# Attention in groups of three score steps, with expansions in the score banks and two accumulator banks

### What is the reference?

```python
q = (rmsnorm(c_q, q_norm_g) @ w_uq).reshape(B, S, 16, 192)      # 128 plain + 64 rotated
kv = (rmsnorm(c_kv, kv_norm_g) @ w_ukv).reshape(B, S, 16, 256)  # 128 keys + 128 values
s = einsum('bhqd,bhkd->bhqk', q, k) * 192 ** -0.5
p = softmax(where(key_pos <= q_pos, s, -1e30))
o = einsum('bhqk,bhkd->bhqd', p, v)
```

### Which lines change?

Score steps are issued three at a time: step g uses the banks 2(g mod 3) and the one after it, so scores take banks 0 to 5. The values of the first two steps of a group follow directly behind the next group's scores; all expansions and turns come ahead of the values of the third step, and they use score banks, after the exponential that reads them, and are emptied before the next scores write there. Passes alternate between the accumulator banks 6 and 7. The rotation of the queries becomes an item of its own in the order of VectorE, behind the masks. Query parts and the row order of the last row are moved, and the parts run 126 instead of 117 blocks ahead. At the start of the stage 15 units are expanded in the banks 4, 7, 0 and 6, the first scores are issued ahead of the last tile of latents, ScalarE also empties value units, and two table activations move by two tiles.

```diff
+GROUP = 3
+N_FIRST = 15
+FIRST_BANKS = (4, 7, 0, 6)
...
-             first(3), before(3, 0) + before(3, 1), own(3, range(1, 7)), before(3, 2)]
+             first(3), before(3, 0), own(3, range(1, 7)), before(3, 1) + before(3, 2)]
...
+        self.groups = [self.steps[i:i + GROUP] for i in range(0, len(self.steps), GROUP)]
+        self.unit, self.units, self.order = {}, [], []
+        self.in_bank = {b: None for b in range(8)}
+        self.exp_of = {}
...
-        if key[0] in ("qn", "qr") or key[0] == "k" and key[2] < 6:
+        if key[0] in ("qn", "qr") or key[0] == "k" and key[2] < 6 or len(self.units) < N_FIRST:
             by = "act"
-        u = dict(id=key, by=by, no=len(self.units) + 1, bank=(4, 5, 7)[self.spin % 3])
-        self.spin += 1
-        u["before"] = self.in_bank[u["bank"]]
-        self.in_bank[u["bank"]] = u
+        if self.spots is None:
+            bank = FIRST_BANKS[len(self.units) % len(FIRST_BANKS)]
+        else:
+            bank = self.spots.pop(0)
+        u = dict(id=key, by=by, no=len(self.units) + 1, bank=bank, before=self.in_bank[bank], exp=self.exp_of.get(bank, 0))
+        self.in_bank[bank] = u
...
+    def scores(self, q):
+
+        self.order.append(("qk", q, dict(self.in_bank)))
+        for st in self.groups[q]:
+            for b in (2 * (st["g"] % 3), 2 * (st["g"] % 3) + 1):
+                self.in_bank[b], self.exp_of[b] = None, st["g"] + 1
+
     def parts(self):
         out = []
         for hd in range(NHEAD):
             two = lambda *key: [(key, 0), (key, 1)]
-            tile = lambda t: two("k", hd, t) + two("v", hd, t)
-            out += two("qn", hd, 0) + two("qr", hd, 0)
-            for t in range(8):
-                out += tile(t)
-            out += two("qn", hd, 1) + two("qr", hd, 1)
-            for t in range(8, 16):
-                out += tile(t)
+            out += two("qn", hd, 0) + two("qr", hd, 0) + two("k", hd, 0)
+            for t in range(1, 16):
+                if t != 7:
+                    out += two("k", hd, t)
+                if t == 6:
+                    out += two("k", hd, 7) + two("qn", hd, 1) + two("qr", hd, 1)
+                out += two("v", hd, t - 1)
+            out += two("v", hd, 15)
...
-            return min(len(parts), int((x + 117) * 72 / 260))
-
-        while done < due(-1):
+            return min(len(parts), int((x + 126) * 72 / 260))
+
+        self.spots = None
+        while done < 2 * N_FIRST:
             self.put(parts[done])
             done += 1
-            if done == 12:
-                self.order.append(("tail15",))
+        self.scores(0)
+        self.order.append(("tail15",))
+        self.tail_after = [self.in_bank[6], self.in_bank[7]]
+        self.first_out = {0: self.in_bank[6], 1: self.in_bank[7]}
+        self.spots = [1, 2, 3]
+        turning = []
+        while done < 2 * N_FIRST + 6:
+            self.put(parts[done])
+            if parts[done][0][0] == "qr" and done % 2:
+                turning.append(self.unit[parts[done][0]])
+            done += 1
         turns = []
-        self.order.append(("qk", 0))
-        n_groups = len(self.steps) // 2
-        for q in range(n_groups):
-            pr = (self.steps[2 * q], self.steps[2 * q + 1])
-            if q + 1 < n_groups:
-                self.order.append(("qk", q + 1))
+        for q, pr in enumerate(self.groups):
+            if q + 1 < len(self.groups):
+                self.scores(q + 1)
             for st in pr:
                 runs = []
                 for u in st["es"]:
@@ -321,30 +345,43 @@
                 if runs:
                     self.mask_no[st["g"]] = len(self.mask_no) + 1
                     self.order.append(("min", st))
-            for st in pr:
+            self.order += [("rot", u) for u in turning]
+            turning = []
+            for n, st in enumerate(pr):
                 g = st["g"]
                 hd = st["es"][0]["hd"]
                 i = g - self.first_step[hd]
+                if n == len(pr) - 1:
+                    goal = due(g)
+                    goal += (goal - done) % 2
+                    count = (goal - done) // 2 + len(turns)
+                    self.spots = [0, 2, 4][:count] if count < 4 else [0, 2, 1, 3, 0, 2, 1, 3][:count - 2] + [4, 5]
+                    while done < goal:
+                        self.put(parts[done])
+                        if parts[done][0][0] == "qr" and done % 2:
+                            turning.append(self.unit[parts[done][0]])
+                        done += 1
+                    if done == len(parts) and not self.last_exp:
+                        self.last_exp = len(self.units)
+                    for P_ in turns:
+                        self.order.append(("turn", self.new_unit("turn", P_)))
+                    turns = []
...
+                self.order.append(("pv", st, cut if early else 0, n_es))
+                if ends and not early:
+                    self.order.append(("fin", st["es"][-1], True))
+                    turns.append(st["es"][-1]["P"])
...
-            return ps[:, 2 * (st["g"] % 2) + u["o"] // 4, u["o"] % 4 * 128:(u["o"] % 4 + u["n"]) * 128]
+            return ps[:, 2 * (st["g"] % 3) + u["o"] // 4, u["o"] % 4 * 128:(u["o"] % 4 + u["n"]) * 128]
...
-        def scores(q):
-            pr = (HP.steps[2 * q], HP.steps[2 * q + 1])
-            h.wait_ge(s["exp"], 2 * q)
-            h.wait_ge(s["ck_a"], 2 * NU)
-            h.wait_ge(s["ck_v"], 2 * NU)
-            h.wait_ge(s["kp"], NT)
+        def scores(q, held):
+            pr = HP.groups[q]
+            if q == 0:
+                h.wait_ge(s["raw"], n_lat(NU))
+                h.wait_ge(s["kp"], NT - 1)
+                h.wait_ge(s["krs"], 1)
+            else:
+                h.wait_ge(s["exp"], GROUP * q)
+                h.wait_ge(s["kp"], NT)
...
+                for r in range(2):
+                    if held[2 * (st["g"] % 3) + r] is not None:
+                        out_of_unit(held[2 * (st["g"] % 3) + r])
...
+                bank = 6 + u["P"] % 2
                 if u["begins"]:
-                    if u["P"]:
-                        h.wait_ge(s["on"], u["P"])
+                    if u["P"] >= 2:
+                        h.wait_ge(s["on"], u["P"] - 1)
                     else:
-                        h.wait_ge(s["ck_a"], 2 * NU - 2)
+                        out_of_unit(HP.first_out[u["P"]])
+                        h.wait_ge(s["ck_a" if u["P"] == 0 else "ck_v"], 2 * NU)
...
+                for u in HP.tail_after:
+                    out_of_unit(u)
+                h.wait_ge(s["exp"], 1)
+                tail(NU - 1, (6, 7, 0))
             elif it[0] == "qk":
-                scores(it[1])
+                scores(it[1], it[2])
...
         def exps(q):
-            for st in (HP.steps[2 * q], HP.steps[2 * q + 1]):
-                g, sb_ = st["g"], 2 * (st["g"] % 2)
+            for st in HP.groups[q]:
+                g, sb_ = st["g"], 2 * (st["g"] % 3)
                 h.wait_ge(s["qk"], g + 1)
                 if g >= 4:
                     h.wait_ge(s["pv"], g - 3)
-                else:
+                if g == 0 or g == 3:
+                    h.wait_ge(s["cn"], NU)
+                elif g == 2:
+                    h.wait_ge(s["kpc"], 6)
+                    h.wait_ge(s["kpw"], 3)
+                elif g == 7:
                     h.wait_ge(s["kpc"], 8)
                     h.wait_ge(s["kpw"], 6)
-                e.activation(out=pT[g % 4], in_=ps[:, sb_:sb_ + 2, :], func=AF.Exp).then_inc(s["exp"], 1)
-
+                e.activation(out=pT_of(g), in_=ps[:, sb_:sb_ + 2, :], func=AF.Exp).then_inc(s["exp"], 1)
...
+            elif it[0] == "rot":
+                rotate(it[1])
```

More of the change, by code:

```diff
@@ L337, in walk @@
                     turns.append(st["es"][cut - 1]["P"])
[L338 to L347, removed]
+                if g == len(self.steps) - 1:
+                    self.zb_after = [self.in_bank[4], self.in_bank[5]]
+                    self.order.append(("zb", range(8)))
+                self.order.append(("pv", st, cut if early else 0, n_es))
+                if ends and not early:
+                    self.order.append(("fin", st["es"][-1], True))
+                    turns.append(st["es"][-1]["P"])
                 if hd == 0 and 4 <= i < 12:
@@ L354, in walk @@
                         self.order.append(("own", k))
[L355 to L361, removed]
         self.order += [("zb", range(8, 12)), ("zb", range(12, 16))]
-        while self.spin % 3 != 2:
-            self.spin += 1
+        self.spots = [7]
         for P_ in turns:
@@ L377, in __init__ @@
         self.held = {b: ("exp", len(HP.steps)) for b in range(4)}
-        self.held.update({6: ("on", 4 * NHEAD), 7: ("dve_out", HP.dve_n)})
+        for b in range(4):
+            if HP.in_bank[b] is not None:
+                self.held[b] = (HP.in_bank[b]["by"] + "_out", HP.in_bank[b]["out"])
+        self.held.update({6: ("on", 4 * NHEAD - 1), 7: ("dve_out", HP.dve_n)})
```

(112 more changed lines are left out.)

33 lines of the change are left out of this document (19 added, 14 removed).

### What did one profiled run look like?

The page is one execution under the profiler, slowest core; times in us unless marked ns, Lnnn a source line. Parts: engine busy times, 40 slices in busy tenths (PEclk is TensorE's granted clock), DMA queues, the critical chain, the costliest instruction groups (busy, mean ns, idle before and its releaser), DMA issues.

```text
span 3176.6 us, 62651 instructions; the slowest of 8 cores (3127.6 to 3176.6 us)
## 1 busy us (share of the span) xinstructions
PE 3069.5 (97%) x25760; PEld 1829.1 (58%) x25760; DVE 1037.1 (33%) x1866; ACT 1032.7 (33%) x1265; POOL 526.3 (17%) x689
## 2 busy tenths in 40 slices
PE   7999999999999999999989999999999999999999
PEld 4555567777777777777755545444444444444444
DVE  5443353434434434433340004226042111111114
ACT  5655544445444454444431112112110000000012
POOL 1000032333322332232211110000000000000010
PEclk9988999999999999999978999999999999999999
DMA  8875400000100000000076785355444444444485
GB/s 145 133 119 93 77 4 8 22 9 22 22 15 9 8 9 8 8 9 9 2 146 113 128 145 80 54 86 93 79 77 69 75 79 75 77 76 78 75 166 172
DMA packets 50537, 212.20 MB, mean 67 GB/s; under 512 B 5970, under 2 KB 6226, under 8 KB 46930
## 3 DMA queue, kind: packets, MB, share of 16 engines
q0 software_dynamic: 42192, 178.21, 33.8%
q1 hardware_dynamic: 8066, 29.99, 3.3%
HBM read 377.98 MB, written 8.39 MB: 122 GB/s over the span
## 4 chain that ended last, share of the span: by engine, by line
PE 92%; DVE 3%; issue 2%; ACT 1%; DMA 1%; DVEq 0%; POOL 0%; ACTq 0%; POOLq 0%
PE ps L910 35%; PE ps L817 8%; PE ps L767 8%; PE ps L850 7%; PE ps L673 7%; PE ps L761 6%; PE ps L811 5%; PE ps L1024 3%; PE ps L1081 3%; PE ps L976 2%; PE ps L936 1%; PE ps L964 1%; DMA AR<-xaT 1%; PE ps L674 1%; PE ps L727 1%
## 5 line engine op out<-in xcount | busy, mean ns | idle before, releaser
L910 PE MATMUL ps<-AR 128*128 128x512 bf16 x5088 | 1119.5, 383 | 0.0
L910 PEld LDWEIGHTS ps<-AR 128*128 128x128 bf16 x5088 | 501.0, 99 | 607.4 <-issue 46.1
L1188 ACT ACTIVATE AR<-ps 128x1024 bf16<-128x1024 f32 x520 | 504.0, 1021 | 591.3 <-PE ps L817 591.3
L767 PE MATMUL ps<-AR 128*128 128x512 bf16 x1280 | 347.1, 384 | 17.1 <-DVE AR L1414 4.5
L850 PE MATMUL ps<-AR 128*128 128x129 bf16 x4160 | 329.7, 221 | 17.6 <-DVE AR L1500 17.3
L850 PEld LDWEIGHTS ps<-AR 128*128 128x128 bf16 x4160 | 270.4, 98 | 85.5 <-issue 40.3
L1474 DVE CAST AR<-ps 128x512 bf16<-128x512 f32 x256 | 177.1, 692 | 401.7 <-PE ps L761 399.9
L673 PE MATMUL ps<-AR 128*128 128x512 bf16 x1024 | 285.3, 409 | 20.4 <-DMA AR<-xaT 20.2
L761 PE MATMUL ps<-AR 128*128 128x128 bf16 x4096 | 290.4, 221 | 2.1 <-ACT AR L1177 2.1
L817 PE MATMUL ps<-AR 128*128 128x256 bf16 (+1 forms) x2560 | 280.1, 258 | 0.0
L761 PEld LDWEIGHTS ps<-AR 128*128 128x128 bf16 x4096 | 255.4, 99 | 33.2 <-issue 4.2
(11 more groups left out here) (166 smaller groups left out, 2540.7 us busy)
## 6 DMA issues: line engine op xcount, KB each, us to landing
AR<-wts POOLq DMA_DIRECT2D x256, 512.0 KB, 6.2
AR<-xaT POOLq DMA_DIRECT2D x14, 2048.0 KB, 15.2
AR<-xoT SPq DMA_DIRECT2D x16, 512.0 KB, 5.7
AR<-xo SPq DMA_DIRECT2D x8, 1024.0 KB, 11.3
y<-AR SPq DMA_DIRECT2D x16, 512.0 KB, 5.7
AR<-xaT POOLq DMA_DIRECT2D x8, 512.0 KB, 30.2
AR<-xqT POOLq DMA_DIRECT2D x2, 2048.0 KB, 15.2
AR<-rows SPq DMA_DIRECT2D x12, 256.0 KB, 8.3
```

Source lines behind the costliest of these rows:

```text
L767: ins = e.matmul(ps[:, bank, :], w[:, k, c0:c0 + 128], mv, start=(k == 0), stop=(k == 3))
L910: ins = e.matmul(ps[:, b + half, :], w3[:, k, :], act(k)[:, half * 512:(half + 1) * 512], start=(k == 0), stop=(k == 15))
L1188: e.activation(out=pT[g % 4], in_=ps[:, sb_:sb_ + 2, :], func=AF.Exp).then_inc(s["exp"], 1)
```

### What were the times without the change?

| what | value |
|---|---|
| time, median of 3 runs | 3159.06 us (3158.18 to 3161.82) |
| the profiled execution, its own time | 3178.12 us |
| its span on the slowest core | 3176.6 us |
| PE busy | 3069.5 us, 97% |
| ACT busy, DVE busy | 1032.7 us, 1037.1 us (33% each) |
| value matmuls, line 850 | 329.7 us busy, 17.6 us idle before |
| 64-row score matmuls, line 811 | 163.7 us busy, 22.0 us idle before |
| exponentials, line 1188 | 504.0 us busy in 520 instructions |

### What was expected?

The prediction took the attention stage to be bound by TensorE, losing time only to shape changes and bank waits. Its terms, 17 + 16 + 10 + 8 + 8 - 4 = 55 us saved, gave 3104 us, range 3075 to 3138.

### Did it help?

Change in run time: -2.5%.

The kernel after takes 3082.74 us (median), the kernel before 3159.94 us: a ratio of 0.9751, 95% interval 0.9724 to 0.9779, so 77 us less. Some executions of most kernels were disturbed and took longer: the ratios leave them out, the times are medians of all executions and lie within 0.6 us of the medians without them, and the one experiment for which that does not hold gives its two undisturbed times.

A forecast was written before the change was run, and what follows sets the result against it.

The forecast's parts named there:

- first step: Attention stage, about 390 to 1640 us: every matmul stays, so only losses from shape changes and bank waits can move.
- Two accumulator banks: First value matmul of a pass waits for the normalisation, 17.3 us over 46 waits; two accumulators save about 16 us.
- Rotated queries: Waits for rotated queries cost 14.7 us in 7 waits; earlier query parts and new row order save about 10 us.
- Fewer changes of shape: Between score and value matmuls: 260 groups become 174, at about 0.2 us each, saving 17 us.
- new waits: Expansions share score banks, so they wait for exponentials and the next scores for eviction: 4 us lost.
- The start of the stage: Second pair of scores waits 3.23 us for the first exponential, clock falls; scores ahead of the last tail save some 8 us.
- Slow clock behind the rotation waits: Attention stage: as rotation waits go, the slow clock behind them goes too, an estimated 8 us saved.

The follow-up runs named there:

- the one experiment for which that does not hold: Kernel before with sine activations moved, parts 126 instead of 117 blocks ahead, second half of queries expanded one value unit earlier: 3145.6 and 3145.7 us.

### Why was the prediction right, and where its sum was wrong?

The direction and the range held: 3104 us forecast, 3082.7 us measured, down from 3159.9 us. The sum behind it was 55 us, all in the attention stage. The measured 77 us are two causes, and the prediction had only one of them. That the total still came near is partly luck: a cause of 32 us was missing, and the stage it did describe gave 46 us instead of 55 us.

- **The cause it left out: two activations of the latent stage, 32 us.** The change also moves two sine activations of ScalarE two tiles later. At the old place ScalarE waited 6.8 us for VectorE's angles, TensorE then stood still for 3.5 us (136 to 140 us on core 3), and some microseconds behind that the granted clock was 0.81 for 160 us on six of eight cores, which costs 160 x 0.19 = 30 us. With this move alone the old kernel took 3128.9 us, 31.6 us less; with it undone the new kernel took 3115.3 us, 32.6 us more. The prediction took its evidence from the stage that the change is about, and its first step, that only the attention stage's losses can move, was the one that failed.
- **The attention stage gives 46 us, and in sum it is idle time.** Between the kernel with only the sines moved (3128.9 us) and the new one (3082.7 us) lie 46.1 us. TensorE's waits from the last latent matmul to the last value matmul add up to 62.4 us in the first and 16.2 us in the second, on core 3 of each: 46.2 us less. The waits for the division went down by 18.4 us and those for the rotation by 14.7 us. Another 18.4 us, which the forecast had in none of its terms, went ahead of the expansions (18.8 to 0.4 us), and new waits of 8.1 us came, for banks that VectorE empties and for GpSimd's copies. Between step 24 and step 480 of the 520 the stage went from 1065.3 to 1036.6 us, while TensorE's busy time rose from 1024.7 to 1028.2 us: what fewer changes of shape and a faster clock gave there was taken by waits too short to be listed as idle.
- **Two accumulator banks, forecast 16 us.** The waits for the division fell from 17.6 + 1.9 us (ahead of values and of turns) to 1.1 us, so the size fits the waits of the old order; no run has two banks in the old order. In the new one the bank is worth far more: with all passes in one bank it took 3174.3 us, 91.5 us more, because two steps of values stand back to back and nothing covers the division (82.4 us in 58 waits). So the bank is also the condition for the other moves.
- **Rotated queries, forecast 10 us.** All seven waits, 14.7 us, went. The reason given, earlier parts and the new row order, is only half of it: with the sines moved, earlier queries and parts 126 instead of 117 blocks ahead, in the old order and with one accumulator, the kernel took 3145.6 us against 3128.9 us without them. The rotation waits went there too, but VectorE now worked on the rotation ahead of the division and the masks: the waits of the values for the division grew from 17.6 to 45.2 us, and 11.5 us of waits for the masks were new.
- **Fewer changes of shape, forecast 17 us, and new waits, forecast 4 us.** The price of a change was about right: cutting each group's scores into two pieces again showed 0.17 us against the 0.2 us assumed, which makes 86 x 0.17 = 15 us for the groups saved. The mis-sized term is the new wait. The last expansion sits in a bank of the third score step, and emptying it ends a median 0.18 us late: 19.6 us in all. Expansions that begin in a bank just after an exponential has read it come late by another 16 us between steps 24 and 480. Both hide in gaps too short to be listed as idle, and with 4.4 us of listed waits for emptied banks they make about 40 us where the sum had 4 us.
- **The start of the stage, forecast 8 us.** From the last latent matmul to the end of the first 24 steps the stage took 87.2 us with only the sines moved and 78.7 us in the new kernel: 8.5 us. The size fits, the reason only in part: besides the 3.2 us wait for the first exponential, two waits of 7.2 us ahead of the first expansions went, and 4.4 us of others came. The last 40 steps, which the prediction did not name, gave 8.6 us (90.5 to 81.9 us). Their listed waits fell from 10.8 to 6.4 us, but not those for exponentials (5.5 and 5.1 us); the rest was not taken apart.
- **Slow clock behind the rotation waits, forecast 8 us.** With only the sines moved, four of the seven waits of 2.1 us were followed by a stretch at the lower level of the clock (a mean of 0.66 over the 5 us from 555, 633, 937 and 1241 us of core 3), which makes 4 x 5 x 0.34 = 7 us; in the new kernel the stretch from 440 to 1476 us is at 1.00. No run isolates this gain, so that it was realised is an inference. The account of busy time in the middle of the stage bears it out: fewer changes of shape and the clock take off about 20 us, and the two hidden waits add about 33 us. Each listed wait also hides some 0.16 us in busy time, as a 128-column matmul is shown as busy for 220 ns where the next can start 57 ns behind it; 70 such waits became 11, about 10 us less. That makes 3 us more, where 3.5 us were measured.

### What carries over to other kernels?

Read every hunk of a change against the trace, the small ones in other stages too: the two lines that had nothing to do with its name gave 32 of 77 us. A short stall can cost far more than its length when the clock behind it stays low, so look at the granted clock of each core after each wait of some microseconds. Resources and order have to be changed together: the second accumulator bank could save at most 19.5 us of waits in the old order and was worth 91 us in the new, and earlier queries without it made the kernel slower. Where a matmul engine looks busy all the time, read the distances between single starts at each change of bank: here they showed 36 us.

### What did the runs show of the hardware?

- A pause of TensorE of 3.5 us in the latent stage, which all eight cores shared, was followed some microseconds later by a granted clock of 0.81, neither full nor half, held for about 160 us and on some cores only: two to eight of them, always in pairs, in the kernel before, six or eight in the new kernel with the activations put back, none where the pause was missing. A pause alone is not enough: with the sines moved, TensorE stood still for 4.7 us until 370 us of core 3, and no 0.81 followed. What selects the place and the cores was not found.
- A change between 64-row and 128-row matmuls and back costs about 0.17 us by the experiment and 0.19 us by the distances between single starts.
- A late bank can hide inside a run of matmuls: the trace lists no idle time for 19.6 us of waiting for VectorE, nor for nearly all of 16 us of waiting for ScalarE, as the matmuls before them are still under way (a 128-column one is shown as busy for 220 ns, while the next starts 56 ns behind it). It shows only in the distances between single starts.
